# A decoder trunk on one core: the order of ScalarE's and VectorE's queues at a feed-forward group's last tile

## What was changed

The two queues at a group's last tile.

On ScalarE, the third copy of the last tile moves ahead of the first down unit's high split, the fourth copy from behind the second split to behind the first, and the SiLU from behind the third split to behind the second. On VectorE the tile's sums each move ahead of the low split that stood before them, and the low part of the last hidden tile moves behind the low split of the fourth down unit. No instruction is added, removed or resized.

```diff
@@ fast_act: the end of a group on ScalarE
             fast_copy(act, *end, 0)
             fast_hidden_hi(act, q, g, nf // 2 - 1, 0)
             fast_copy(act, *end, 1)
+            fast_copy(act, *end, 2)
             for d in range(4):
-                if d in (1, 2):
-                    fast_copy(act, *end, d + 1)
-                if d == 3:
-                    silu_act(act, q, nf // 2 - 1, f0, 1)
                 slots_free(act, q, g, d)
                 split_hi(act, u, 0, d, nf)
+                if d == 0:
+                    fast_copy(act, *end, 3)
+                if d == 1:
+                    silu_act(act, q, nf // 2 - 1, f0, 1)
             fast_hidden_hi(act, *end)
@@ fast_dve: the end of a group on VectorE
             fast_hidden_lo(dve, q, g, nf // 2 - 1, 0)
+            fast_first(dve, *end)
             split_lo(dve, u, 0, 0, nf)
-            fast_first(dve, *end)
+            fast_gate(dve, *end)
             split_lo(dve, u, 0, 1, nf)
-            fast_gate(dve, *end)
+            fast_hidden(dve, *end)
             split_lo(dve, u, 0, 2, nf)
-            fast_hidden(dve, *end)
+            split_lo(dve, u, 0, 3, nf)
             fast_hidden_lo(dve, *end)
-            split_lo(dve, u, 0, 3, nf)
```

## The computation

```python
D_MODEL = 1024; D_FF = 2816          # tokens: 512 + 8*4 = 544

def swiglu(x, w_gate, w_up, w_down):
    return (jax.nn.silu(x @ w_gate) * (x @ w_up)) @ w_down

f1 = swiglu(rmsnorm(x, ffn1_pre_g), ffn1_w_gate, ffn1_w_up, ffn1_w_down)
x = x + 0.5 * rmsnorm(f1, ffn1_post_g)
...                                   # token mixing
f2 = swiglu(rmsnorm(x, ffn2_pre_g), ffn2_w_gate, ffn2_w_up, ffn2_w_down)
x = x + 0.5 * rmsnorm(f2, ffn2_post_g)
```

## The kernel as it stood

| | |
|---|---|
| measured, median of 3 | 1140.06 us (1137.98 to 1143.65) |
| the profiled execution | 1142.68 us, span 1140.9 us |
| PE busy | 1079.9 us (95%) |
| DVE busy | 798.3 us (70%) |
| ACT busy | 461.8 us (40%) |
| POOL busy | 277.4 us (24%) |
| DMA | 92.04 MB, mean 81 GB/s |
| mean granted TensorE clock | 0.957 |

### Profiler output for the unedited kernel

The page is one execution under the profiler, slowest core; times in us unless marked ns, Lnnn a source line. Parts: engine busy times, 40 slices in busy tenths (PEclk is TensorE's granted clock), DMA queues, the critical chain, the costliest instruction groups (busy, mean ns, idle before and its releaser), DMA issues. The chain is left out here.

```text
span 1140.9 us, 23394 instructions
## 1 busy us (share of the span) xinstructions
PE 1079.9 (95%) x9138; PEld 1056.2 (93%) x9138; DVE 798.3 (70%) x1224; ACT 461.8 (40%) x776; POOL 277.4 (24%) x217
## 2 busy tenths in 40 slices
PE   6999999999999999999699989899999999999996
PEld 6999999999999999999577789899999999999995
DVE  5667699436975787888669536767578983399646
ACT  6423456315654344522134433433235552256520
POOL 0220665034530000120213000004126531355101
PEclk9999999999999889999779989889999999999998
DMA  6222222422324121232601003103142324223212
GB/s 215 92 84 96 88 102 74 134 88 75 110 74 130 38 71 56 79 76 75 67 2 39 2 1 95 56 19 111 55 130 76 109 75 146 75 74 110 92 56 79
DMA packets 35400, 92.04 MB, mean 81 GB/s; under 512 B 10368, under 2 KB 12928, under 8 KB 35328
## 3 DMA queue, kind: packets, MB, share of 16 engines
q1 hardware_dynamic: 34320, 88.78, 25.3%
q10 hardware_dynamic: 1008, 2.27, 0.6%
HBM read 87.76 MB, written 3.28 MB: 80 GB/s over the span
## 5 line engine op out<-in xcount | busy, mean ns | idle before, releaser
L315 PE MATMUL ps<-xh,wh 128*128 128x272 f32 x816 | 194.7, 301 | 16.0 <-DVE xl L499 8.6
L811 PE MATMUL ps<-seven,wh 128*128 128x272 f32 x1024 | 195.5, 287 | 6.6 <-ACT silu L825 6.6
L315 PE MATMUL ps<-xh,wl 128*128 128x272 f32 x816 | 190.9, 297 | 0.0
L315 PE MATMUL ps<-xl,wh 128*128 128x272 f32 x816 | 190.1, 296 | 0.0
L298 DVE TENSOR_TENSOR wl<-raw,wh 128x1024 fp32r<-128x1024 f32 (+1 forms) x99 | 119.1, 1205 | 100.5 <-ACT wh L293 100.1
L811 PEld LDWEIGHTS ps<-seven,wh 128*128 128x128 f32 x1024 | 159.7, 188 | 7.4 <-ACT silu L825 7.4
L293 ACT ACTIVATE wh<-raw 128x1024 fp32r<-128x1024 f32 (+1 forms) x99 | 100.2, 1020 | 158.8 <-PE ps L315 73.5
L315 PE MATMUL ps<-hh,wh 128*128 128x272 f32 x704 | 157.9, 291 | 0.4 <-DVE hl L863 0.4
L315 PEld LDWEIGHTS ps<-xh,wh 128*128 128x128 f32 x816 | 140.7, 197 | 18.6 <-DVE wl L298 9.0
L315 PE MATMUL ps<-hh,wl 128*128 128x272 f32 x704 | 156.5, 290 | 0.0
L315 PE MATMUL ps<-hl,wh 128*128 128x272 f32 x704 | 156.4, 289 | 0.0
(11 more groups left out here) (348 smaller groups left out, 1920.6 us busy)
## 6 DMA issues: line engine op xcount, KB each, us to landing
raw<-in_w_gu SPq DMA_DIRECT2D x88, 512.0 KB, 3.7
raw<-in_w_d SPq DMA_DIRECT2D x32, 512.0 KB, 3.6
raw<-in_w_in SPq DMA_DIRECT2D x19, 512.0 KB, 3.6
raw<-in_w_d SPq DMA_DIRECT2D x16, 384.0 KB, 3.0
raw<-in_w_out SPq DMA_DIRECT2D x8, 512.0 KB, 3.6
out_y<-x SPq DMA_DIRECT2D x16, 136.0 KB, 1.8
x<-in_x ACTq DMA_DIRECT2D x4, 272.0 KB, 5.5
x<-in_x SPq DMA_DIRECT2D x4, 272.0 KB, 6.6
```

Source lines behind the costliest of these rows:

```text
L315: last = pe.matmul(out[:, n], left[:, s, j], right[:, j, n * H:n * H + H], start=first and opens and j == order[0], stop=final and closes ...
L811: last = pe.matmul(out, left[:, j], right[:, j], start=m in (0, 1, 3) and j == 0 and left is hi and right is high, stop=j == 3 and left is ...
```

## A guess before measuring

The prediction took TensorE to bound the kernel where the change acts. It summed -6.6 us for the copies and +8.6 us for longer hidden-tile waits to +2 us net: 1142 us, range 1138.5 to 1145.5.

## Measured

New time over old: 1.0064, so slower.

Over 22 runs each, taken side by side, the changed kernel took 1145.06 us (1138.26 to 1153.17) and the kernel before 1138.62 us (1130.58 to 1145.25). The ratio is 1.0064, with a 95% interval of 1.0042 to 1.0087: slower, by 4.8 to 9.9 us. The profiled execution of the changed kernel took 1151.29 us, span 1149.5 us, and so lies near the slow end of its 22 runs; that of before took 1142.68 us.

A forecast was written before the change was run, and what follows sets the result against it.

The forecast's parts named there:

- within 0.5%: Whole kernel: the time stays within 0.5% of the kernel before, chance 0.88; slower by over 0.5% had 0.07.
- the four waits for the ScalarE copy would go: Ends of the four fast groups: TensorE's waits of about 1.65 us for the copy behind the first split go, -6.6 us.
- the hidden tile would come no earlier: Group ends: the down product needs the last hidden tile, no earlier than before; in the last group TensorE wants it at 1081.1 us.
- The size of the longer waits for the hidden tile: All four group ends: TensorE waits longer for the last hidden tile, +8.6 us in sum.
- The last group end: Last fast group: hidden tile's low part, behind the fourth low split, comes at 1083.7 us instead of 1083.07; 0.6 us net loss.
- part of the delay would be absorbed: Fourth down unit's transfer: starts 0.93 us later, but some of that may be absorbed, since it ran apparently beside the third's.
- The other three ends: Other three group ends: a little slack before the hidden tile is missed, net between 0 and +0.8 us there.
- the sum of the waits is the change of the time: Whole kernel: waits removed and added, -6.6 and +8.6 us, were summed to a time change of +2 us net.
- The way to a slower end that was named: All four group ends: the whole 0.93 us of later transfer on top of the 0.6, +6.1 us, 1146.2 us.

The follow-up runs named there:

- last exchange alone: The kernel before with only the last hidden tile's low part moved behind the fourth down unit's low split on VectorE: 1141.38 us, ratio 1.0017.

## Review

### Why the time came out above the forecast

The forecast was 1142 us, +2 us net, with 0.88 on "within 0.5%". Measured was a ratio of 1.0064 (1.0042 to 1.0087), which is 0.0064 x 1138.6 = +7.3 us. The median of 1145.06 us lies just below the forecast's upper bound of 1145.5, but only because that bound was counted from 1140.06 us, the median of three runs of the kernel before; counted as a change, it allowed +5.4 us.

The main cause: at the end of each of the four fast groups (the groups of eight hidden tiles, which feed eight down units) TensorE now stands still for 2.15 to 2.67 us in one piece ahead of the eighth hidden tile, where its longest pause was 1.63 to 1.66 us before. In the profile its granted clock falls to 0.50 behind each of the four and costs about 1.7 us more. With the last hidden tile taken ahead of the fourth down unit's splits on both engines, and all else as changed, the pause was gone, the clock stayed at 1.00 at all four ends, and the kernel took 1130.35 us instead of 1145.06.

- **That the four waits for the ScalarE copy would go: right.** They were 6.6 us in all in the kernel before, and the changed kernel's waits have none of them.
- **That the hidden tile would come no earlier, so that TensorE gives the gain back there: right.** It stands behind the fourth down unit's transfer and high split on ScalarE and, in the new order, behind the low split of 1.23 us on VectorE as well. With ScalarE's new order alone, and VectorE's as before, 6.6 us of waits for the copy turned into 6.0 us more for the hidden tile, and the kernel took 1139.74 us, ratio 1.0013 (0.9982 to 1.0044) to before.
- **The size of the longer waits for the hidden tile, put at +8.6 us: nearly right.** Measured was 9.6 - 0.4 = 9.2 us, so the waits are +2.6 us net and not +2. By the profiles, ScalarE's new order alone turns the 7.0 us of waits before into 6.4; with VectorE's sums ahead of the low splits as well, which start the fourth unit's transfer later, they are 8.2; with the fourth low split ahead of the hidden tile too, 9.6. The last group end, for which +0.6 us was worked out, lost only 2.15 - (1.63 + 0.39) = 0.13 us. Counted from the tile's second ScalarE copy, the fourth unit's transfer started 7.76 us later in place of 7.18 (a delay of 0.58 us, where 0.93 had been worked out), but it took 3.91 us in place of 5.22 and so landed 0.73 us sooner; that part of the delay would be absorbed had been left open as possible. The other three ends lost 0.67, 0.82 and 1.03 us, where the forecast allowed up to 0.8.
- **That the sum of the waits is the change of the time: wrong. This is the step that failed.** The forecast added idle time only and had no term for the speed of the matmuls behind it; the clock was put at nothing without a reason given. In the profile of before its four pauses of 1.63 to 1.66 us did leave the clock at 1.00, but no row there showed what a longer one would do. In the changed kernel's profile the four falls cost 6.8 us and the waits 2.6. Over all runs the mean granted clock was 0.9538 in the changed kernel (22 runs) and 0.9584 in the one before (34 runs); 0.0046 of some 1140 us is 5.2 us of lost clock, and with 2.6 us of waits 7.8 us, against +7.3 measured. So, beyond what happened before, about three falls of 1.7 us each happen in a mean run: a rough estimate, since the two sets of runs were not taken side by side (the 34 have a median of 1139.44 us, the 22 behind the ratio one of 1138.62) and the clock scatters by about 0.004 from run to run.
- **The way to a slower end that was named: the wrong one.** It put the loss in a full 0.93 us of later transfer, on top of the 0.6, at each of the four ends: +6.1 us of waits and 1146.2 us. The waits rose by 2.6 us, not by 6.1. That the number is close is luck; the mechanism is not what happened.

The Trainium skill, in "TensorE: Matmul & The Clock Gate", section "HAM oscillation — how this bites in real kernels", tells of a kernel in which TensorE waits for data between bursts of matmuls and then starts the next burst at the halved clock. The traces here agree in kind: 0.50 behind each of the changed kernel's four pauses. They differ in two points: the waits in the Trainium skill's example are about 3 to 5 us, while here pauses of 1.82 to 2.67 us were followed by a fall, and TensorE restarts here at 1.00 before the clock falls. What was measured here decides.

What stays open: why, with the hidden tile's low part alone moved back ahead of the fourth low split, one pause of 1.82 us was followed by a fall and others of 1.92 and 2.00 us in the same execution were not, so that the length of a pause is not all that decides; and how much of the gain of 9.1 us over the kernel before, where the waits account for 6.6, is clock that the pauses of 1.65 us cost in executions other than the profiled one. The mean clock of the faster kernel (0.9606 over 9 runs, against 0.9584) gives 2.5 us for it, but the place is not shown: the clock also falls away from the group ends, and how often it does differs between executions. With the low part alone moved back, the profiled execution shows 0.958 over its 1139.0 us, 47.8 us of lost clock, against 49.1 us in that of before, although it has two falls at group ends and the one before has none; away from them it lost over 4 us less. So single profiled executions are compared here place by place and not by their times. Not tried either is the hidden tile ahead of the fourth splits in the kernel before, without the rest of the change.

### What to carry to other kernels

Moving an instruction ahead in one engine's queue helps only if the next thing that the bottleneck engine needs also comes sooner; look down its queue for the second wait before counting the first as saved. What feeds TensorE must not stand in a queue behind work that waits for a transfer and is needed only three units later: taking the hidden tile ahead of that unit's splits made the changed kernel 14.7 us faster, and with the rest of the change it is 9.1 us faster than the kernel before. And count TensorE's idle time by the piece, not by the sum, since a pause that grows may cost as much again in slower matmuls behind it; the windows' granted clock shows it, the list of waits does not.

### What the runs showed of the hardware that was not expected

How the pauses of TensorE at the group ends and the granted clock behind them went together, in five profiled executions:

| kernel | pauses over 1 us | granted clock behind them |
|---|---|---|
| before | 1.63, 1.64, 1.65, 1.66 | 1.00 |
| ScalarE's order alone | 1.50, 1.54, 1.67, 1.68 | 1.00 |
| last exchange alone | 1.59, 1.64, 1.65, 1.69 | 1.00 |
| hidden tile's low part back ahead of the fourth low split | 1.82, 1.92, 2.00, 2.51 | 0.50 behind 1.82 and 2.51, 1.00 behind the others |
| changed | 2.15, 2.33, 2.47, 2.67 | 0.50 |

Of the twelve pauses up to 1.69 us none was followed by a fall, of the three from 1.82 to 2.00 us one was, of the five from 2.15 us all were. These are counts from one execution of each kernel and no threshold. The fall does not show at once: TensorE restarts at 1.00 and the half clock comes within the next 3 us, when the engine is fully busy again. The mean granted clock of a run and its time go together (0.960 in the fastest run of the changed kernel, 1138.26 us; 0.945 in the slowest, 1153.17 us). The kernel before spreads too, from 0.966 at 1131.06 us to 0.951 at 1147.12 us, so the falls at the group ends are not the only ones that come and go.
